# A decoder block's head loop written out with its small tasks at other places, and attention's output split as it leaves PSUM

## The chip, the cores and the metric

The kernel runs on one core of one Trainium2 chip. The metric is the device time of one execution in microseconds. All sizes below are in float32 unless a tile is named as fp32r, the form in which the large matmuls read their operands.

## What is computed

The block takes x of 256 tokens by 2048 channels. Cut to what matters here:

```python
xn = rmsnorm(h, mix_norm_g)
proj = xn @ w_in                       # 2048 x 9728: q, k, v; q_h, f_h, i_h, og_h; two gates
o_a = sliding_window_sink_attention(q_a, k_a, v_a, sinks)   # 16 heads of 64, window 128
o_h = hgrn2_recurrence(q_h, f_h, i_h, lb)                   # 8 heads of 128, gated recurrence
o_h = rmsnorm(o_h, hgrn_norm_g) * silu(og_h)
merged = sigmoid(g0) * (o_a @ w_br_attn) + sigmoid(g1) * (o_h @ w_br_hgrn)
h = h + merged @ w_out
h = h + hierarchical_moe(rmsnorm(h, moe_norm_g), ...)       # 32 experts, 2 for each token
return rmsnorm(h, final_norm_g)
```

## The kernel before

**Large products.** Every dense product up to w_out is made of three fp32r matmuls, high x high, high x low and low x high, with 128 x 128 activations as weights of TensorE and 512 columns of the weight matrix streaming (`project`, L799 to L801). A *unit* is 4 blocks of 128 rows of a weight matrix by 512 columns, 1 MB. There are four unit slots. For each unit SyncE loads it as it is (w_raw), ScalarE copies it into its high part (`split_hi`, w_hi, L567), VectorE subtracts to get the low part (`split_lo`, w_lo, L1144), and TensorE uses it. One *k-step* is one block of 128 rows: 2 token blocks x 3 matmuls = 6 matmuls. A unit slot is loaded again once TensorE has used the unit in it (`unit_used`). The activations have a high and a low part too (act_hi, act_lo).

**Order of the program.** Twelve units for attention's q, k and v; then a loop over eight *heads*, each with 8 units: four for the q, f, i and output gate columns of HGRN head i (into PSUM pair[0], k-steps 0 to 15), four for 512 columns of the gates (into pair[1], k-steps 16 to 31, written KD + k with KD = 16). Then four chunks of the two branch projections (`branch_chunk`), four of w_out, the router, and 32 experts in groups of four.

**Small tasks.** Inside a head's k-steps TensorE also runs two attention heads and one HGRN head, as tasks behind a given k-step (the table `tasks`). Attention: transposes of q and k (a_transpose, L831), scores (L840, L841), transposes of the probabilities (a_probT, L850), values (L857 to L859). HGRN: transposes of q and f (h_transpose, L866), level products 0 to 8 (h_level, L886 for levels 0 to 6, L881 and L876 for 7 and 8), h_values (L896 to L898), and the output's transposes (h_outT, L903). Between them VectorE and ScalarE do the softmax, the level arithmetic (L1232 to L1237), the masks (L1246), the reduction (L1254 to L1260), and the RMS norm with its root (L1124 to L1129) and row scaling (L1270). The places before are

```python
tasks = {2: [a_transpose], 3: [a_scores], 9: [a_probT], 11: [a_values],
         KD + 1: [h_transpose], KD + 3: [h_level(0), h_level(1)], KD + 4: [h_level(2)],
         KD + 5: [h_level(3)], KD + 6: [h_level(4)], KD + 7: [h_level(5)],
         KD + 8: [h_level(6)], KD + 9: [h_level(7)], KD + 11: [h_level(8)],
         KD + 12: [h_values]}
```

and h_outT comes after the last k-step of the head. All engines work their own instructions in the order of the program; they meet at semaphores only. So on VectorE and ScalarE a split stands in line with a head's small work: lo(u) and hi(u) in `head` say where (lo(8) and lo(9) are units 0 and 1 of the next head).

**After the loop.** oT holds attention's and HGRN's outputs, 8 blocks each. Before the first branch chunk ScalarE copies all 16 blocks into act_hi in four pieces (`o_split_hi`, L609) and VectorE subtracts into act_lo (L1279); the chunk's unit u waits for piece u. The head loop and the loop over branch chunks are loops of the program on each engine (Fori), with waits (`settle`) ahead of addresses that depend on the loop's count.

Of the kernel before, what the change touches and what calls it, by code (L numbers as in the profile page):

```python
# [40 lines left out]
KS = 8  # L41
# [88 lines left out]
def settle(eng, sem):  # L130

    eng.wait_ge(sem, 16 * 3)
# [6 lines left out]
def hybrid_block(nc, x, w_in, attn_sinks, hgrn_lb_logits, hgrn_norm_g, w_br_attn, w_br_hgrn, w_out,  # L141
# [3 lines left out]
    with ctx:  # L145
# [30 lines left out]
        norm_g = sb("norm_g", [P, D])  # L176
        qa = sb("qa", [P, TB, W_ATT])
        kv = sb("kv", [P, TB, 2 * KV])
# [3 lines left out]
        m_hi = another_name("m_hi", [P, KD, T], o_at)  # L182
        oaT, ohT = oT[:, 0:HEADS, :], oT[:, HEADS:KD, :]
        hT = actT
        cst = sb("cst", [P, K_END])
        sinks = sb("sinks", [P, 2 * HEADS])
# [109 lines left out]
        oaT_done = sem("oaT_done")  # L296
# [74 lines left out]
        wr = qa[:, :, :].rearrange("p a n -> p (a n)")[:, 0:KD * NR].rearrange("p (k n) -> p k n", k=KD)  # L371
        br = kv[:, 0, 0:NR]
# [14 lines left out]
        wo_k = w_out[0].rearrange("(k p) n -> p k n", p=P)  # L387
        w1_p = w1[0].rearrange("e (p k) f -> e p k f", p=P)
        w3_p = w3[0].rearrange("e (p k) f -> e p k f", p=P)
        w1_k = w1[0].rearrange("e (k p) f -> e p k f", p=P)  # L390
        w3_k = w3[0].rearrange("e (k p) f -> e p k f", p=P)
# [159 lines left out]
        def _(act):  # L551
# [50 lines left out]
            def o_split_hi(g):  # L602

                if g == 0:
                    act.wait_ge(unit_used, N_UNITS)
                    act.wait_ge(oaT_done, HEADS)
                if g == 2:
                    act.wait_ge(ohT_done, HEADS + ONE)
                nc.scalar.activation(act_hi[:, 4 * g:4 * g + 4, :], oT[:, 4 * g:4 * g + 4, :], ACT.Copy).then_inc(o_hi_ready, 1)  # L609

            def head(i, last):
# [4 lines left out]

                act.wait_ge(qkT_ready, i + 1 + ONE)
                act.wait_ge(score_ready, i + ONE)
                nc.scalar.activation(qkT, bank_t.rearrange("p (a t) -> p a t", a=2), ACT.Copy).then_inc(qkT_copied, 1)
                hi(2)  # L620
                hi(3)
                act.wait_ge(max_ready, i + 1)
                for h in range(2):
# [5 lines left out]
                hi(4)  # L629
                act.wait_ge(probT_ready, i + 1)  # L630
                act.wait_ge(oT_ready, i + ONE)
                nc.scalar.activation(probT[:, 0, :], bank_t[:, 0:3 * P], ACT.Copy).then_inc(probT_copied, 1)
                nc.scalar.activation(probT[:, 1, :], bank_o[:, 0:3 * P], ACT.Copy).then_inc(probT_copied, 1)
                act.wait_ge(oT_ready, i + 1 + ONE)
                settle(act, c_in)
                nc.scalar.activation(oaT[:, bass.ds(i, 1), :].rearrange("p a t -> p (a t)"), four[:, 0, 0:T], ACT.Copy)\
                    .then_inc(oaT_done, 1)
                hi(5)
# [6 lines left out]
                act.wait_ge(ho_ready, i + ONE)  # L645
                nc.scalar.activation(irow, pair[0][:, :, 2 * HW:3 * HW], ACT.Copy).then_inc(pair0_act, 1)
                hi(6)
                act.wait_ge(qfT_ready, i + 1)
                act.wait_ge(level_mm, i * 9 + ONE)
                nc.scalar.activation(qT, bank_t[:, 0:T], ACT.Copy, scale=Q_SCALE).then_inc(qT_copied, 1)  # L650
                hi(7)
                hi(8)
                act.wait_ge(level_mm, i * 9 + 9 + ONE)
                nc.scalar.activation(crossT, bank_t[:, 0:P], ACT.Copy).then_inc(cross_copied, 1)
                hi(9)
                act.wait_ge(ho_ready, i + 1 + ONE)
                for b in range(TB):
                    mean_square(b, es[:, b, 0:HW], bank_o[:, b * HW:(b + 1) * HW], HW, 4).then_inc(ho_sq, 1)
                if last:
                    o_split_hi(0)  # L660
                    o_split_hi(1)
                act.wait_ge(ohT_ready, i + 1)
                settle(act, c_in)
                nc.scalar.activation(ohT[:, bass.ds(i, 1), :].rearrange("p a t -> p (a t)"), bank_t[:, 0:T], ACT.Copy)\
                    .then_inc(ohT_done, 1)

                act.wait_ge(unit_used, i * HU + (N_PRO + HU))
                settle(act, c_in)
                nc.scalar.activation(gates[:, :, bass.ts(i, CH)], pair[1][:, :, :], ACT.Tanh, scale=0.5)\
                    .then_inc(pair1_act, 1)  # L670
            with act.Fori(0, HEADS - 1) as i:
                head(i, False)
# [846 lines left out]
```

## Time and profile before

| | us |
|---|---|
| median of 3 runs (1716.33 to 1716.86) | 1716.34 |
| the profiled execution | 1717.33 |
| its span, first to last instruction | 1715.4 |
| head loop, 93.9 to 550.5 | 456.6 |
| branch and output projections, 550.5 to 745 | 194.5 |
| router and experts, 745 to the end | 970.4 |

Over the span TensorE's matmuls are busy for 1323.3 us (77%), weight loads for 906.5 (53%), VectorE for 571.9 (33%), ScalarE for 365.1 (21%). These are means over stages with different limits: in the page's slices the DMA engines are busy 4 to 6 tenths in the head loop and 9 tenths or more in the second half, and TensorE 9 tenths in the first half and 5 to 8 in the second. A busy TensorE is shown with modelled ends: a 512-column matmul is drawn 0.39 us long, while the next one starts 0.23 us after it. Distances between starts are therefore the better measure.

### The profile page before, as it was taken

To read this page: it belongs to the slowest core of one execution; us is meant where nothing else is said; L and a number is where in the kernel's file an instruction comes from. 1 tells how busy PE (TensorE), PEld (TensorE's weight loads), DVE (VectorE), ACT (ScalarE), POOL (GpSimd) and SP (SyncE) were. 2 spreads that over 40 slices of the span, in tenths; PEclk is the share of its full clock that TensorE was granted. 3 is DMA by queue.
4 is the path that set the end of the run, shared out by engine and by line. 5 is a ranking of instruction groups with operands and counts; after the bars stand their busy time and mean duration, and the time that the engine had idled before them with its cause. 6 is when DMAs were issued, how large, how long until landed. Compare 5 with 4: busy or idle time off the path is not lost.

```text
span 1715.4 us, 23510 instructions
## 1 busy us (share of the span) xinstructions
PE 1323.3 (77%) x9374; PEld 906.5 (53%) x9374; DVE 571.9 (33%) x943; ACT 365.1 (21%) x496; POOL 10.8 (1%) x44
## 2 busy tenths in 40 slices
PE   5999999999999999976585575774765855756744
PEld 4877777777777888862252252442432522523522
DVE  6356575657567555430010110100100201102003
ACT  3443334333434333310000000010010100000100
POOL 0000000000000000000000000000000000000000
PEclk9999999999999999988898898897987988988977
DMA  6554445444544657769999999999999999999995
GB/s 235 187 171 140 147 147 155 138 147 147 158 137 145 194 181 266 270 247 406 425 418 425 429 402 428 426 417 426 424 416 426 429 424 427 426 427 426 414 428 209
DMA packets 150185, 526.93 MB, mean 307 GB/s; under 512 B 11136, under 2 KB 76944, under 8 KB 116496
## 3 DMA queue, kind: packets, MB, share of 16 engines
q1 hardware_dynamic: 145136, 524.09, 77.6%
q10 hardware_dynamic: 5024, 2.49, 0.5%
q8 instruction: 18, 0.29, 0.1%
q14 instruction: 7, 0.06, 0.0%
HBM read 524.46 MB, written 2.10 MB: 307 GB/s over the span
## 4 chain that ended last, share of the span: by engine, by line
PE 51%; DMA 31%; DVE 7%; issue 5%; ACT 4%; SPq 1%; DVEq 0%; ACTq 0%
DMA wslot<-in_w 29%; PE pair L1040 10%; PE pair L799 9%; PE pair L801 8%; PE pair L800 8%; PE four L1016 7%; PE four L1070 3%; PE pair L1058 3%; ACT w_hi L567 2%; DMA wslot<-in_w_in 2%; DVE w_lo L1144 1%; ACT gates L737 1%; DMA norm_g<-in_mix_norm_g 1%; DVE wslot L1188 1%; SPq L452 0%
## 5 line engine op out<-in xcount | busy, mean ns | idle before, releaser
L1040 PE MATMUL pair<-wslot,gates 128*32 128x256 f32 x4096 | 318.2, 479 | 237.1 <-DMA wslot<-in_w 219.6
L1040 PEld LDWEIGHTS pair<-wslot,gates 128*32 128x32 f32 x4096 | 178.6, 137 | 381.0 <-issue 334.4
L1144 DVE TENSOR_TENSOR w_lo<-wslot,w_hi 128x2048 fp32r<-128x2048 f32 x108 | 247.1, 2289 | 177.0 <-ACT w_hi L567 176.9
L799 PE MATMUL pair<-w_hi,act_hi 128*128 128x512 f32 x736 | 301.4, 409 | 2.6 <-issue 1.7
L801 PE MATMUL pair<-w_hi,act_lo 128*128 128x512 f32 x736 | 289.2, 393 | 0.0
L800 PE MATMUL pair<-w_lo,act_hi 128*128 128x512 f32 x736 | 288.4, 392 | 0.0
L567 ACT ACTIVATE w_hi<-wslot 128x2048 fp32r<-128x2048 f32 x108 | 205.6, 1913 | 182.1 <-DMA wslot<-in_w_in 84.5
L1430 DVE SCALAR_TENSOR_TENSOR oT<-oT,pair 128x128 f32<-128x128 f32 x32 | 9.2, 288 | 638.3 <-ACT oT L747 638.3
L799 PEld LDWEIGHTS pair<-w_hi,act_hi 128*128 128x128 f32 x736 | 139.0, 189 | 36.9 <-issue 7.3
L801 PEld LDWEIGHTS pair<-w_hi,act_lo 128*128 128x128 f32 x736 | 138.7, 188 | 30.8
L800 PEld LDWEIGHTS pair<-w_lo,act_hi 128*128 128x128 f32 x736 | 139.3, 189 | 25.4
L1058 PE MATMUL pair<-wslot,oT 128*32 128x512 f32 x1024 | 121.8, 603 | 33.7 <-ACT oT L749 18.6
L1016 PE MATMUL four<-oT,gates 128*128 128x128 f32 x512 | 116.0, 389 | 10.4 <-DVE oT L1402 8.8
L1016 PEld LDWEIGHTS four<-oT,gates 128*128 128x128 f32 x512 | 112.9, 311 | 19.6 <-DVE resid L1440 14.6
L747 ACT ACTIVATE oT<-pair 128x128 f32<-128x128 f32 x32 | 8.9, 278 | 477.4 <-PE pair L1040 477.4
L1434 DVE COPY gates<-pair 32x512 f32<-32x512 f32 x64 | 44.2, 691 | 170.9 <-PE pair L1058 169.9
L1058 PEld LDWEIGHTS pair<-wslot,oT 128*32 128x32 f32 x1024 | 32.1, 110 | 100.4 <-issue 65.8
L752 ACT ACTIVATE gates<-pair 32x512 f32<-32x512 f32 x64 | 37.6, 587 | 148.3 <-PE pair L1058 147.5
L1070 PE MATMUL four<-gates,oT 128*128 128x512 f32 x128 | 56.8, 597 | 13.1 <-DVE gates L1434 13.1
L737 ACT ACTIVATE gates<-four 128x1024 f32<-128x1024 f32 x16 | 16.4, 1024 | 211.8 <-PE four L1016 211.8
L1440 DVE TENSOR_TENSOR resid<-resid,four 128x512 f32<-128x512 f32 x64 | 44.1, 689 | 19.7 <-PE four L1070 19.7
L799 PE MATMUL pair<-w_hi,m_hi 128*128 128x512 f32 x128 | 50.2, 392 | 0.0
(200 smaller groups left out, 782.4 us busy)
## 6 DMA issues: line engine op xcount, KB each, us to landing
wslot<-in_w SPq DMA_DIRECT2D x192, 2048.0 KB, 19.3
wslot<-in_w_in SPq DMA_DIRECT2D x44, 1024.0 KB, 5.1
wslot<-in_w_in SPq DMA_DIRECT2D x128, 256.0 KB, 3.5
wslot<-in_w_out SPq DMA_DIRECT2D x16, 1024.0 KB, 5.1
wslot<-in_w_br_attn SPq DMA_DIRECT2D x8, 1024.0 KB, 5.0
wslot<-in_w_br_hgrn SPq DMA_DIRECT2D x8, 1024.0 KB, 5.1
resid<-in_x SPq DMA_DIRECT2D x4, 1024.0 KB, 7.7
result<-resid SPq DMA_DIRECT2D x4, 512.0 KB, 2.8
```

The lines of the kernel that those rows point to most:

```text
L567: nc.scalar.activation(w_hi[:, u % UNITS], w_raw[:, u % UNITS], ACT.Copy).then_inc(hi_ready, 1)
L752: nc.scalar.activation(yg[q * SL:(q + 1) * SL, c * CH:(c + 1) * CH], yp[c * SL:(c + 1) * SL, :], ACT.Copy).then_inc(yg_act, 1)
L799: nc.tensor.matmul(dst[:, b, :], xh, wh, start=(k == first), stop=False)
L800: nc.tensor.matmul(dst[:, b, :], xh, wl, start=False, stop=False)
L801: last = nc.tensor.matmul(dst[:, b, :], xl, wh, start=False, stop=(k == end - 1))
L1016: last = nc.tensor.matmul(flat4[:, k * P:(k + 1) * P], hn_rows[:, b, :, k], gh[:, b, :], start=(b == 0), stop=(b == TB - 1))
L1040: last = nc.tensor.matmul(hp[c * SL:(c + 1) * SL, 0:2 * P], xg[:, kk, q * SL:(q + 1) * SL], wslot[:, 2 * half:2 * half + 2, k * CH + c * P ...
L1058: last = nc.tensor.matmul(yp[c * SL:(c + 1) * SL, :], ghT[:, k * SL:(k + 1) * SL], slot_w2(4 + k // 2)[:, k % 2, c * CH:(c + 1) * CH], sta ...
L1070: nc.tensor.matmul(four[:, c, :], swT[:, b * P:(b + 1) * P], yg[:, c * CH:(c + 1) * CH], start=True, stop=True).then_inc(back_ready, 1)
L1144: nc.vector.tensor_tensor(w_lo[:, u % UNITS], w_raw[:, u % UNITS], w_hi[:, u % UNITS].bitcast(F32), ALU.subtract)\
L1434: nc.vector.tensor_copy(yg[q * SL:(q + 1) * SL, c * CH:(c + 1) * CH], yp[c * SL:(c + 1) * SL, :])\
L1440: nc.vector.tensor_tensor(h_c, h_c, four[:, c, :], ALU.add).then_inc(scattered, 1)
```

## The change

The head loop is written out for its eight heads on every engine but SyncE and GpSimd, and the branch chunks' loop on ScalarE and VectorE; addresses become constants and the `settle` waits go. The small tasks stand at other k-steps, and h_values and h_outT of a head move into the next head's k-steps 2 and 6 (for the last head, the first branch chunk's). ScalarE's and VectorE's order follows: gate tanh, squares and output copy of head i - 1 stand between the first splits of head i (`gate_tanh`, `hgrn_squares`, `hgrn_out`, `hgrn_rows`), and the splits inside a head stand elsewhere. Attention's output leaves PSUM as a high part (oa_hi, in the place of oT's first half) and a low part (oa_lo, in the place of qa) in each head, so that `o_split_hi` and `o_split_lo` handle only HGRN's eight blocks. The merged activations' high part stays in the same memory, with its blocks' places turned by eight (m_place). The score and value products of the two halves are issued in turns. The router's weights get a place of their own.

```diff
-            with pe.Fori(0, HEADS) as i:
+            def small_tasks(i):
...
-                    for h in range(2):
-                        r = slice(h * DH, (h + 1) * DH)
+                    half = [slice(h * DH, (h + 1) * DH) for h in range(2)]
+                    for h, r in enumerate(half):
                         nc.tensor.matmul(four[:, h, 0:P], qkT[r, 0, 0:P], qkT[r, 1, 0:P], start=True, stop=True)
+                    for h, r in enumerate(half):
                         last = nc.tensor.matmul(four[:, h, P:3 * P], qkT[r, 0, P:T], qkT[r, 1, :], start=True, stop=True)
...
+                    o = [four[h * DH:(h + 1) * DH, 0, :] for h in range(2)]
                     for h in range(2):
...
+                        nc.tensor.matmul(o[h][:, P:T], vs[:, 0, :], probT[:, h, P:2 * P], start=True, stop=False)
+                    for h in range(2):
+                        nc.tensor.matmul(o[h][:, P:T], vs[:, 1, :], probT[:, h, 2 * P:3 * P], start=False, stop=True)
+                    for h in range(2):
+                        last = nc.tensor.matmul(o[h][:, 0:P], vs[:, 0, :], probT[:, h, 0:P], start=True, stop=True)
...
-                            pe.wait_ge(oaT_done, i + 1)
+                            pe.wait_ge(oa_lo_ready, i + 1)
...
+                return ({7: [a_transpose], 9: [a_scores], 15: [a_probT], KD + 1: [a_values],
+                         KD + 3: [h_transpose], KD + 5: [h_level(0), h_level(1)], KD + 7: [h_level(2)],
+                         KD + 8: [h_level(3)], KD + 9: [h_level(4)], KD + 11: [h_level(5)],
+                         KD + 12: [h_level(6)], KD + 13: [h_level(7)], KD + 15: [h_level(8)]},
+                        {2: [h_values], 6: [h_outT]})
+
+            later = {}
+            for i in range(HEADS):
+                tasks, after = small_tasks(i)
...
                         project(pair[u // CU], u, k)
+                        for task in later.get((u // CU) * KD + k, ()):
+                            task()
                         for task in tasks.get((u // CU) * KD + k, ()):
                             task()
-                h_outT()
+                later = after
...
                     if first:
-                        pe.wait_ge(o_lo_ready, u + 1)
                         if u == 0:
+                            pe.wait_ge(oa_lo_ready, HEADS)
...
+                        if u >= CU // 2:
+                            pe.wait_ge(o_lo_ready, u - CU // 2 + 1)
```

ScalarE's and VectorE's order in head i, after the change:

```python
# ScalarE
if i:
    gate_tanh(i - 1)
hi(2)
if i:
    hgrn_squares(i - 1)
hi(3)
if i:
    hgrn_out(i - 1)
# copy of qkT; hi(4); exponentials; hi(5); copies of probT; tanh of es; irow
act.wait_ge(oT_ready, i + 1 + ONE)
nc.scalar.activation(oa_hi[:, i, :], four[:, 0, 0:T], ACT.Copy).then_inc(oa_hi_ready, 1)
# hi(6); copy of qT; hi(7), hi(8), hi(9); copy of crossT
# VectorE
lo(2)
if i:
    hgrn_rows(i - 1)      # wait for the squares, root, row scaling into oh
lo(3)
# masks and maxima; lo(4); scaling of the probabilities; lo(5); qrow, orow, lbs
dve.wait_ge(oa_hi_ready, i + 1)
nc.vector.tensor_tensor(oa_lo[:, :, i * P:(i + 1) * P], ...).then_inc(oa_lo_ready, 1)
# fT, qp, kq; lo(6); levels 1 to 3; lo(7); levels 4 to 6; masks; level 7
lo(8)
# reduction into hatt
lo(9)
```

The first branch chunk has ScalarE's order gate_tanh(7), split 2, hgrn_squares(7), o_split_hi(2), split 3, hgrn_out(7), o_split_hi(3), and VectorE's split 2, hgrn_rows(7), o_split_lo(2), split 3, o_split_lo(3).

## Rows read from the trace of the kernel before

**Rows 1.** The page, part 4: the chain that ended last, shares by line.
```profile
DMA wslot<-in_w 29%; PE pair L1040 10%; PE pair L799 9%; PE pair L801 8%; PE pair L800 8%; PE four L1016 7%; PE four L1070 3%; PE pair L1058 3%; ACT w_hi L567 2%; DMA wslot<-in_w_in 2%; DVE w_lo L1144 1%; ACT gates L737 1%; DMA norm_g<-in_mix_norm_g 1%; DVE wslot L1188 1%; SPq L452 0%
```
**Rows 2.** Windows view, head loop: length, busy by engine, PEclk, DMA share, GB/s.
```profile
93.90:550.50 456.60, 432.73 (x2369) 333.65 (x2367) 287.10 (x538) 179.62 (x259) 10.55 (x40) 1.00 0.48 148
```
**Rows 3.** Waits of PE, head loop: us in total, times, longest.
```profile
PE four L903 <- DVE wslot L1270: 8.4, 8, 1.3
PE four L886 <- DVE wslot L1237: 7.3, 16, 0.8
```
**Rows 4.** Timeline of PE in three heads: start, us, line, operation, idle before.
```profile
103.48 0.39 PE L799 MATMUL pair<-w_hi,act_hi 128*128 128x512 f32 x1
...
108.69 0.39 PE L801 MATMUL pair<-w_hi,act_lo 128*128 128x512 f32 x1
109.79 0.87 PE L850 MATMUL four<-cst,wslot 128*128 128x128 f32 x6 [0.71 <-DVE wslot L1201]
110.42 0.47 PE L799 MATMUL pair<-w_hi,act_hi 128*128 128x512 f32 x1
...
113.36 0.43 PE L857 MATMUL four<-wslot 128*64 128x128 f32 x2
...
113.64 0.32 PE L857 MATMUL four<-wslot 128*64 128x128 f32 x1
...
122.54 0.39 PE L801 MATMUL pair<-w_hi,act_lo 128*128 128x512 f32 x1
...
123.13 0.48 PE L799 MATMUL pair<-w_hi,act_hi 128*128 128x512 f32 x1
...
130.00 0.40 PE L801 MATMUL pair<-w_hi,act_lo 128*128 128x512 f32 x1
...
130.71 0.50 PE L799 MATMUL pair<-w_hi,act_hi 128*128 128x512 f32 x1
...
131.97 0.40 PE L801 MATMUL pair<-w_hi,act_lo 128*128 128x512 f32 x1
132.74 0.45 PE L886 MATMUL four<-wslot 128*64 128x64 f32 x8 [0.37 <-DVE wslot L1237]
133.12 0.50 PE L799 MATMUL pair<-w_hi,act_hi 128*128 128x512 f32 x1
...
137.77 0.50 PE L799 MATMUL pair<-w_hi,act_hi 128*128 128x512 f32 x1
...
262.95 0.39 PE L801 MATMUL pair<-w_hi,act_lo 128*128 128x512 f32 x1
...
265.02 0.49 PE L799 MATMUL pair<-w_hi,act_hi 128*128 128x512 f32 x1 [0.23 <-issue]
...
547.72 0.39 PE L801 MATMUL pair<-w_hi,act_lo 128*128 128x512 f32 x1
...
550.51 0.50 PE L799 MATMUL pair<-w_hi,act_hi 128*128 128x512 f32 x1 [0.95 <-DVE act_lo L1279]
```
**Rows 5.** Timeline of DVE in the first head, the same columns.
```profile
103.19 1.14 DVE L1188 TENSOR_TENSOR wslot<-four,cst 128x384 f32<-128x384 f32 x2
...
140.57 1.75 DVE L1254 TENSOR_REDUCE norm_g<-norm_g 128x128 f32<-128x896 f32 x1
...
142.82 0.61 DVE L1260 TENSOR_TENSOR wslot<-wslot,norm_g 64x128 f32<-64x128 f32 x2
144.99 2.29 DVE L1144 TENSOR_TENSOR w_lo<-wslot,w_hi 128x2048 fp32r<-128x2048 f32 x1 [1.56 <-ACT w_hi L567]
...
149.62 0.61 DVE L1270 SCALAR_TENSOR_TENSOR wslot<-four,stat,wslot 128x128 f32<-128x128 f32 x2
```
**Rows 6.** Windows view: behind the head loop, and in the output projection.
```profile
551.00:555.00 4.00, 4.00 (x13) 3.10 (x12) 2.95 (x3) 4.00 (x5) 0.00 (x0) 0.59 0.40 155
...
676.00:699.00 23.00, 23.00 (x109) 19.16 (x108) 11.52 (x6) 10.27 (x10) 0.00 (x0) 1.00 0.54 183
```
**Rows 7.** DMA issues: engine, operation, count, KB each, median us to landing.
```profile
wslot<-in_w_in SPq DMA_DIRECT2D x128, 256.0 KB, 3.5
```

More of the change, by code:

```diff
@@ L652, in head @@
                 hi(8)
+                hi(9)
                 act.wait_ge(level_mm, i * 9 + 9 + ONE)
                 nc.scalar.activation(crossT, bank_t[:, 0:P], ACT.Copy).then_inc(cross_copied, 1)
[L655 to L672, printed above, removed]
-            head(HEADS - 1, True)
+            for i in range(HEADS):
+                head(i)
+            gate_tanh(HEADS - 1)
+            split_hi(2, later_loaded(0, 2))
+            hgrn_squares(HEADS - 1)
             o_split_hi(2)
+            split_hi(3, later_loaded(0, 3))
+            hgrn_out(HEADS - 1)
             o_split_hi(3)
@@ L698, in _ @@
             act.dma_start(br[:, NG:NR], b_router_expert[0:1, :].to_broadcast([P, NE])).then_inc(r_in, 16)
-            with act.Fori(1, NC) as c:
+            for c in range(1, NC):
                 branch_chunk(c, False)
@@ L792, in _, with x_parts, o_parts, m_parts @@
             transpose_rows(gates, 0)
[L793 removed]
+            def x_parts(k, b):
+                t = slice(b * P, (b + 1) * P)
+                return act_hi[:, k, t], act_lo[:, k, t]
+            def o_parts(k, b):
+                t = slice(b * P, (b + 1) * P)
+                if k < HEADS:
+                    return oa_hi[:, k, t], oa_lo[:, b, k * P:(k + 1) * P]
+                return act_hi[:, k, t], act_lo[:, k, t]
+            def m_parts(k, b):
+                return o_hi[:, m_place(k), b * P:(b + 1) * P], m_lo[:, b, D + k * P:D + (k + 1) * P]
+            def project(dst, u, k, parts=x_parts, first=0, end=KD):
                 wh, wl = w_hi[:, u % UNITS, k % KU, :], w_lo[:, u % UNITS, k % KU, :]
                 for b in range(TB):
[L797 to L798 removed]
+                    xh, xl = parts(k, b)
                     nc.tensor.matmul(dst[:, b, :], xh, wh, start=(k == first), stop=False)
@@ L946, in branch_chunk @@
                     for k in range(u * KU, (u + 1) * KU):
-                        project(pair[u // 2], u, k, first=u // 2 * KS, end=u // 2 * KS + KS)
+                        project(pair[u // 2], u, k, o_parts, first=u // 2 * KS, end=u // 2 * KS + KS)
+                        if first:
+                            for task in later.get(k, ()):
+                                task()
                     if u == 0 and not first:
@@ L1184, in head @@
                 lo(2)
+                if i:
+                    hgrn_rows(i - 1)
+                lo(3)
                 dve.wait_ge(staged, i * 5 + 5)
@@ L1305, in _ @@
             merge_chunk(0, True)
-            with dve.Fori(1, NC) as c:
+            for c in range(1, NC):
                 merge_chunk(c, False)
```

136 lines of the change are left out of this document (68 added, 68 removed).

## The prediction

> **What bounds the kernel now.** I read the page's chain of work first, then the stages cut into windows, then what TensorE waited for, then TensorE's and VectorE's rows in order of time. The chain's lines show two regimes: the experts' stage follows its weights from DRAM (wslot<-in_w 29% of the span), everything before follows the three matmul lines L799 to L801, 8 to 9% each [rows 1]. The stretch that the change rewrites is the head loop, from 93.90 to 550.50 us: 456.6 us with TensorE busy for 432.7 by the modelled ends, at granted clock 1.00, and DMA at 0.48 [rows 2]. So TensorE is the bound there, in two parts: matmuls and waits.
>
> The matmuls come 0.2265 us apart (23 starts between 103.48 and 108.69 [rows 4]). A head has 8 units x 24 = 192 of them, 43.5 us, against 456.6 / 8 = 57.1 us per head. The other 13.6 us are the small tasks and what TensorE waits for inside them. I cost a task as the distance from the last projection matmul before it to the first one after it, less 0.2265. The profile's own idle figure is smaller, because it starts at a modelled end (0.39 us after a start) and not at the next possible start.
>
> **What the change removes.** Four transposes without a wait cost 123.13 - 122.54 - 0.23 = 0.36 us [rows 4]; that is my floor for transposes, 0.09 each.
>
> Probability transposes (L850, six): 110.42 - 108.69 - 0.23 = 1.50 us against a floor of 0.55 [rows 4]. They wait for VectorE's last scaling. VectorE needs 109.79 - 103.19 = 6.6 us from its first mask to their start, one weight split of 2.29 us included [rows 4, 5], and it starts late, because a split of the next unit lies ahead of the masks. Scores and transposes stay six k-steps apart (9 to 15 instead of 3 to 9), 36 x 0.2265 = 8.2 us. The split that delayed the masks is now ahead of the scores by several steps, so 6.6 us fit with 1.5 to spare. Gain 0.95 x 8 = 7.6 us.
>
> Output transposes (L903, two), at the head's very end: 265.02 - 262.95 - 0.23 = 1.84 us, floor 0.18 [rows 4]. Seven heads: 11.6 us. The last one runs into the split of the whole output: 550.51 - 547.72 - 0.23 = 2.56 us, floor 0.18, 2.4 us. These tasks move to k-step 6 of the next head (of the first branch chunk for the last head), h_values to k-step 2. In sum 14.0 us; the waits view has 8.4 us of it as idle time [rows 3]. The chunk's first matmul no longer waits for a split of all sixteen blocks: attention's eight are split head by head, HGRN's are wanted eight k-steps later.
>
> Level products (L886, groups of eight): unwaited 130.71 - 130.00 - 0.23 = 0.48 us, waited 133.12 - 131.97 - 0.23 = 0.92 us, where the profile counts 0.37 us idle [rows 4], so its figure is 0.07 short. It has 16 such waits, 7.3 us [rows 3]: 7.3 + 16 x 0.07 = 8.4 us. They come where a split lies between two rounds of level arithmetic and the next group is one k-step away. In the new order the one split inside (after level 3) is followed by a distance of two steps (KD+9 to KD+11). A round of level arithmetic takes under 1.4 us, since the group between 130.00 and 130.71 is unwaited one k-step (1.36) behind its predecessor [rows 4]; I estimate 1.0. From group 3's end VectorE needs 1.0 + 2.29 + 1.0 = 4.3 us; TensorE arrives after 3 x 1.36 + 0.48 = 4.6 us. All 8.4 us go.
>
> Value products: six matmuls per half, and the second half starts 0.28 us behind the first, 113.64 against 113.36, each at its own columns of the array [rows 4]. Written in turns, the halves start together: 0.28 x 8 = 2.2 us. The Trainium skill (TensorEngine Tiling (Array Packing), Theoretical Speedup) says that output widths of 64 or less can go up to 2x as fast; by that the task would lose half, not a quarter, for 2.5 us more in all. No row here shows the halves starting together. The score products get the same edit, and I cost it at nothing, bounded by nothing and by half of what four transposes take (0.2 x 8 = 1.5 us); their halves are two by two on different rows already.
>
> The clock: behind the 2.8 us hole at 548 us the granted clock is 0.59 on average from 551 to 555 us [rows 6], partly the 1.2 GHz level. Without the hole 4.0 x 0.41 = 1.6 us come back.
>
> Sum of what goes: 7.6 + 14.0 + 8.4 + 2.2 + 1.6 = 33.8 us.
>
> **What it adds.** The subtraction into oa_lo (256 columns on VectorE, some 0.4 us) and the copy into oa_hi (as before, into another type) lie ahead of the level arithmetic, beside two k-steps of matmuls. What I fear is VectorE's order at the turn of a head. Anchor: the first matmul behind level group 6, 137.77 us [rows 4]. New distance from there to the next head's first matmul: three k-steps (4.08), level 7 (0.36) and level 8 (0.18), three refills of 0.1: 4.9 us, so 142.7. VectorE meanwhile does level 6, the masks and level 7 until 140.57, and then the split for that very unit (2.29): 142.9 [rows 5]. TensorE waits 0.2 us. Behind it follow hatt (140.57 to 143.43 now, 2.9), two splits (4.5) and the root with the row scaling (149.62 + 0.61 - 144.99 - 2.29 = 2.95) [rows 5]: 142.9 + 10.3 = 153.2. TensorE reaches the output transposes after seven steps (9.5), h_values (0.6) and refills: 142.9 + 10.3 = 153.2. They meet; 0 to 0.5 us of wait, I take none. Cost 0.2 x 8 = 1.6 us. ScalarE has hgrn_out behind the third unit's copy; a_transpose, which needs it, is a k-step later. SyncE's issues keep order and conditions; a weight unit still has three units of time to land, a 256 KB piece takes 3.5 us [rows 7]. The GpSimd staging waits for later tasks, but so do its readers. The loops over branch chunks written out, the dropped waits on constants and the router weights in a place of their own touch nothing TensorE waits for: nothing, either way. After 555 us I expect the same times, shifted.
>
> Net 33.8 - 1.6 = 32.2 us. The profiled execution took 1717.33 us for a span of 1715.4, 1.0 above the runs' median of 1716.34. Its own time becomes 1685.1, the median 1684.1.
>
> **Rivals.**
> A, the waits move instead of going. Per head the turn chain on VectorE has no slack; if I misjudge it by a split (2.29 us), each output transpose waits that long: 8 x 2.2 = 18 us, 1702; by a third of one, 1690. For: the two sides meet within 0.1 us in my sum. Against: every term is a measured duration. Chance 0.17 for 1690 to 1702.
>
> B, written-out code must be loaded. Seven more copies of a head's code reach TensorE, ScalarE and VectorE, and an engine that outruns its code stands. Place: once or more per head on TensorE's queue. The nearest transfer is a 256 KB piece at 3.5 us [rows 7]; it makes the kernel slower once 33.8 - 1.6 + 3.4 = 35.6 us are lost, ten exposed loads; two per head after the first cost 49 us, 1733. Against: the output projection is written out in the kernel before too, and from 676 to 699 us TensorE is busy for 23.00 of 23.00 us [rows 6]. Chance 0.04. The Trainium skill (Runtime: NRT & Kernel Launch, Instruction fetch mechanics) has the next block of straight code fetched while the current one runs, and a taken branch as what stalls; by it written-out code costs nothing and the loop's turn gains; what a turn may hold is in my 14.0 us already. The trace agrees in the first point, with the 23.00 us above.
>
> C, the expert stage takes the gain back. If the weights' transfers there had run ahead of TensorE, the end would stay: 1716. Against: their first loads are queued on SyncE behind the last output projection unit and wait for units that TensorE has used, so they shift with it. Chance 0.04, 1700 to 1716.
>
> D, more gain: the products run fully side by side (2.5 + 1.5 us), TensorE never waits at the turn (1.6), and short level waits that the profile does not count go too (some 1 us). 1684.1 - 6.6 = 1677.5. Chance 0.10 for under 1679.
>
> **How the numbers follow.** Forecast 0.65 for 1679 to 1690, A 0.17, B 0.04, C 0.04, D 0.10. The range goes from D's end less 2 us for the expert stage's own waits, 1676, to the middle of A, 1697; beyond it lie the rest of A, B, C and a bit of D, near 0.18. A measurement of this kernel tells 0.2% (3.4 us) from no change. Slower is B, 0.03; within 0.2% the rest of B and part of C, 0.03; faster 0.94.
>
> **What would show it.** Right: the head's period falls from 57.1 to about 53.2 us; the waits of probability transposes, level groups and output transposes (L850, L886 and L903 before) for VectorE nearly vanish; a wait of 0.2 us for w_lo stands at each head's first matmul; no fall of the clock between 500 and 600 us; the stages from the second branch chunk on keep their lengths within 1 us. Wrong: the output transposes or the level groups still wait over 0.5 us (A), idle time put down to issue within heads (B), a longer stage after the output projection (C). My forecast fails most easily by the turn chain.

## The result, and the profile after

The changed kernel takes 1685.99 us (median of 4 runs, 1684.12 to 1687.15), the kernel before 1716.49 us (median of 4, the three shown ahead and one more); the ratio is 0.9821, 95% interval 0.9808 to 0.9833, some 30.5 us less. The profiled execution took 1684.12 us, its span is 1682.2 us. I had forecast 1684.1 us, and 1676 to 1697 as range.

The windows of the changed kernel, cut where the same stages begin and end: length, busy time of PE, PEld, DVE, ACT and POOL, granted clock, DMA share, GB/s.

```profile
93.90:519.50 425.60, 423.62 (x2360) 332.14 (x2359) 281.63 (x527) 176.42 (x252) 10.55 (x40) 1.00 0.51 159
519.50:701.20 181.70, 181.68 (x833) 150.82 (x834) 103.01 (x76) 71.73 (x58) 0.00 (x0) 1.00 0.64 222
701.20:727.70 26.50, 18.23 (x86) 13.88 (x87) 14.65 (x56) 4.08 (x8) 0.00 (x0) 0.74 0.67 278
727.70:1682.20 954.50, 613.36 (x5774) 344.90 (x5774) 124.87 (x246) 74.89 (x153) 0.00 (x0) 0.86 0.98 411
```

The first line answers to [rows 2]: the head loop took 456.6 us with 432.7 busy, now 425.6 with 423.6. The gap between length and busy time has shrunk from 23.9 to 2.0 us. The branch and output projections, cut in the same way, took 182.4 us before and take 181.7; the router 26.5 and 26.5; the experts 956.0 and 954.5.

The waits of TensorE in the head loop of the changed kernel are one line, where [rows 3] had 8.4 and 7.3 us and the same view of the kernel before has another 5.5 us for the probability transposes and 1.7 us at the turns of the loop. First two lines of the kernel before, then the changed one.

```profile
PE four L850 <- DVE wslot L1201: 5.5, 8, 0.7
PE pair L799 <- issue: 1.7, 7, 0.3
```

```profile
PE pair L821 <- DVE w_lo L1180: 2.0, 8, 0.3
```

The last matmul of the output projection is the better mark for the change, since nothing behind it was touched. First the kernel before, then the changed one: start, us, line, operation.

```profile
732.53 0.39 PE L801 MATMUL pair<-w_hi,m_lo 128*128 128x512 f32 x1
```

```profile
700.78 0.39 PE L823 MATMUL pair<-w_hi,m_lo 128*128 128x512 f32 x1
```

31.75 us earlier. The remaining 1.5 us between the two spans (33.2) arose in the expert stage, and I put them down to its spread: in the twelve profiles of this study the time from this mark to the span's end lies between 979.8 and 984.1 us, and it does not follow the edits.

TensorE's timeline of the changed kernel shows the tasks as they answer to [rows 4]: probability transposes, value products, the turn of a head, output transposes.

```profile
116.69 0.39 PE L823 MATMUL pair<-w_hi,act_lo 128*128 128x512 f32 x1
116.92 0.81 PE L873 MATMUL four<-cst,wslot 128*128 128x128 f32 x6
117.49 0.48 PE L821 MATMUL pair<-w_hi,act_hi 128*128 128x512 f32 x1
...
120.42 0.44 PE L880 MATMUL four<-wslot 128*64 128x128 f32 x4
120.69 0.39 PE L882 MATMUL four<-wslot 128*64 128x128 f32 x4
120.91 0.39 PE L884 MATMUL four<-wslot 128*64 128x128 f32 x4
...
145.03 0.39 PE L823 MATMUL pair<-w_hi,act_lo 128*128 128x512 f32 x1
145.25 0.38 PE L901 MATMUL four<-wslot 128*128 128x128 f32 x2
145.87 0.47 PE L821 MATMUL pair<-w_hi,act_hi 128*128 128x512 f32 x1 [0.23 <-DVE w_lo L1180]
...
476.27 0.39 PE L823 MATMUL pair<-w_hi,act_lo 128*128 128x512 f32 x1
476.50 0.38 PE L928 MATMUL four<-cst,wslot 128*128 128x128 f32 x2
476.63 0.48 PE L821 MATMUL pair<-w_hi,act_hi 128*128 128x512 f32 x1
```

The probability transposes cost 117.49 - 116.69 - 0.23 = 0.57 us (1.50 before), the output transposes 0.14 us (1.84), both without a wait. The value products come in fours: the two halves run together and their three steps follow each other. The one thing that grew is the turn: 145.87 - 145.03 - 0.23 = 0.62 us from the last matmul of a head to the first of the next, with level product 8 between. That matmul waits for w_lo of the next unit.

VectorE's timeline behind that wait, in the changed kernel: level 6's arithmetic, the masks, level 7's, the split, the reduction.

```profile
140.75 0.29 DVE L1281 TENSOR_TENSOR wslot<-wslot 128x128 f32<-128x128 f32 x1 [1.15 <-PE four L911]
...
141.59 1.28 DVE L1295 TENSOR_TENSOR norm_g<-four,cst 128x448 f32<-128x448 f32 x2
142.79 0.28 DVE L1281 TENSOR_TENSOR wslot<-wslot 128x128 f32<-128x128 f32 x1
143.11 0.29 DVE L1286 TENSOR_TENSOR wslot<-wslot 128x128 f32<-128x128 f32 x1
143.44 2.29 DVE L1180 TENSOR_TENSOR w_lo<-wslot,w_hi 128x2048 fp32r<-128x2048 f32 x1
145.64 1.76 DVE L1304 TENSOR_REDUCE norm_g<-norm_g 128x128 f32<-128x896 f32 x1
```

The split ends at 145.73, and the matmul starts at 145.87.

### The profile page after: what moved, and what is told of

Its sections match the earlier page's. It is cut to its first block, busy times and chain, and to the rows that moved or that the text cites. A ratio compares the mean times of both kernels' runs of the same rounds, so it can differ in the third digit from the quotient of the medians.

```text
span 1682.2 us, 22633 instructions
## 1 busy us (share of the span) xinstructions
PE 1311.3 (78%) x9374; PEld 903.5 (54%) x9374; DVE 572.2 (34%) x949; ACT 363.2 (22%) x494; POOL 10.8 (1%) x44
## 4 chain that ended last, share of the span: by engine, by line
PE 61%; DMA 30%; DVE 5%; issue 2%; ACT 1%; SPq 1%; DVEq 0%; ACTq 0%
DMA wslot<-in_w 30%; PE pair L821 12%; PE pair L823 11%; PE pair L822 11%; PE pair L1076 10%; PE four L1052 7%; PE four L1106 3%; PE pair L1094 3%; DVE w_lo L1180 1%; PE four L911 1%; ACT gates L747 1%; DMA norm_g<-in_mix_norm_g 1%; DVE norm_g L1295 1%; SPq L490 0%; PE pair L1018 0%
## 5 line engine op out<-in xcount | busy, mean ns | idle before, releaser
L821 PE MATMUL pair<-w_hi,act_hi 128*128 128x512 f32 x672 | 274.7, 409 | 1.8 <-DVE w_lo L1180 1.8
L823 PE MATMUL pair<-w_hi,act_lo 128*128 128x512 f32 x672 | 263.3, 392 | 0.0
L822 PE MATMUL pair<-w_lo,act_hi 128*128 128x512 f32 x672 | 262.4, 391 | 0.0
L821 PEld LDWEIGHTS pair<-w_hi,act_hi 128*128 128x128 f32 x672 | 126.4, 188 | 32.5 <-issue 6.9
L823 PEld LDWEIGHTS pair<-w_hi,act_lo 128*128 128x128 f32 x672 | 126.4, 188 | 27.9
L822 PEld LDWEIGHTS pair<-w_lo,act_hi 128*128 128x128 f32 x672 | 126.8, 189 | 22.9
L821 PE MATMUL pair<-w_hi,o_hi 128*128 128x512 f32 x192 | 75.6, 394 | 0.2 <-DVE w_lo L1180 0.2
L822 PE MATMUL pair<-w_lo,o_hi 128*128 128x512 f32 x192 | 74.7, 389 | 0.0
## 6 DMA issues: line engine op xcount, KB each, us to landing
wslot<-in_w SPq DMA_DIRECT2D x192, 2048.0 KB, 19.2
```

Source lines behind the costliest of these rows:

```text
L821: nc.tensor.matmul(dst[:, b, :], xh, wh, start=(k == first), stop=False)
L822: nc.tensor.matmul(dst[:, b, :], xh, wl, start=False, stop=False)
L823: last = nc.tensor.matmul(dst[:, b, :], xl, wh, start=False, stop=(k == end - 1))
```

## The experiments

All times of a run are set beside the kernel before on the same chip; to compare runs with each other I use the mark above (the last matmul of the output projection), which lies ahead of the expert stage's spread.

**The changed kernel again.** No edit.

> The changed kernel once more, as the yardstick for the others of this job and for the spread of its runs (1684.1 to 1687.2 us so far, with 0.5 us for the kernel before). My theory puts 31.8 us of the gain ahead of the expert stage (last matmul of the output projection 732.5 us before, 700.8 us after) and calls the rest chance of the expert stage: this profile should have that matmul at 700.8 within 0.3 us again, whatever its end. The rival, that the written-out code or its loading varies from run to run, would move the 700.8 by 1 to 3 us.

Measured: 1684.79 us (1683.91 to 1685.68), ratio 0.9820 (0.9805 to 0.9834). The mark stands at 700.81 us, 0.03 from the first profile. The head loop repeats to a few hundredths of a microsecond, and the written-out code adds no variation of its own. The kernel before spread from 1713.1 to 1719.7 us beside it, more than the changed one.

**Only the writing-out.** The kernel before, with Python's loops for the program's:

```diff
-            with pe.Fori(0, HEADS) as i:
+            for i in range(HEADS):
...
-            with act.Fori(0, HEADS - 1) as i:
+            for i in range(HEADS - 1):
...
-            with dve.Fori(0, HEADS) as i:
-                chain.enter(i, 40)
-                head(i)
-            chain.leave(HEADS)
+            for i in range(HEADS):
+                head(i)
```

> The kernel before with its head loop written out on TensorE, ScalarE and VectorE and nothing else changed. My theory: the loop's turn is hidden in the wait of the output transposes, so at most 0.3 us a head, 0 to 2 us faster, 1714.5 to 1716.5 us; the waits of L850, L886 and L903 stay at about 5.5, 7.3 and 8.4 us. Rival 'the loop itself cost time': a large part of the 30.5 us, under 1706 us. Rival 'code loading costs': slower than 1720 us, with idle time put down to issue.

Measured: 1711.98 us (1709.84 to 1715.54), ratio 0.9973 (0.9961 to 0.9984), 4.6 us faster: more than my 0 to 2, far from the rival's 10. The timeline of PE in this kernel, at the turn of a head:

```profile
205.12 0.39 PE L801 MATMUL pair<-w_hi,act_lo 128*128 128x512 f32 x1
206.50 0.44 PE L903 MATMUL four<-cst,wslot 128*128 128x128 f32 x2 [1.00 <-DVE wslot L1270]
206.70 0.48 PE L799 MATMUL pair<-w_hi,act_hi 128*128 128x512 f32 x1
```

and the same place in the kernel before:

```profile
207.59 0.44 PE L903 MATMUL four<-cst,wslot 128*128 128x128 f32 x2 [1.04 <-DVE wslot L1270]
208.26 0.49 PE L799 MATMUL pair<-w_hi,act_hi 128*128 128x512 f32 x1 [0.23 <-issue]
```

The wait for VectorE's rows is the same 1.0 us, but the next matmul comes 0.20 us behind the transposes' start and not 0.67. So 0.47 us of the 1.84 us that I had booked as a wait were the turn of TensorE's loop, behind a wait at which its queue had run empty. This run writes out the loops of three engines at once; that it is TensorE's own turn I take from the profile, which puts the idle time there to issue and to no other engine. The probability transposes also cost less, 1.29 to 1.32 us in all heads but the first, instead of 1.39 to 1.50, a mean of 0.16 us less; why, I leave open. Together 7 x 0.47 + 8 x 0.16 = 4.6 us. This profile's mark is at 729.60, only 2.9 us earlier, because one level group of the third head waited 2.2 us for a weight that came late, and the clock fell behind it:

```profile
246.91 1.91 ACT L567 ACTIVATE w_hi<-wslot 128x2048 fp32r<-128x2048 f32 x1 [6.79 <-DMA wslot<-in_w_in]
```

```profile
249.31 0.40 PE L801 MATMUL pair<-w_hi,act_lo 128*128 128x512 f32 x1
251.93 0.70 PE L886 MATMUL four<-wslot 128*64 128x64 f32 x8 [2.23 <-DVE wslot L1237]
```

**TensorE's loop kept, in the changed kernel.** Heads 1 to 7 as a loop on TensorE alone:

```diff
-            later = {}
-            for i in range(HEADS):
+            def one_head(i, later):
                 tasks, after = small_tasks(i)
...
-                later = after
+
+            one_head(0, {})
+            with pe.Fori(1, HEADS) as i:
+                one_head(i, small_tasks(i - 1)[1])
+            later = small_tasks(HEADS - 1)[1]
```

> The changed kernel with heads 1 to 7 as a loop of the program on TensorE only; its small tasks, their places and the other engines are the changed kernel's. In the kernel before, the first matmul behind the output transposes comes 0.69 us after their start; with the loop written out and nothing else it comes 0.20 us after. Theory 1, the turn of TensorE's loop costs that 0.49 us by itself: 7 x 0.49 = 3.4 us more, last matmul of the output projection at 704.2 us. Theory 2, the turn only costs where TensorE's queue has run empty at it (as behind the wait for the output transposes), and with matmuls queued it is hidden: 700.8 to 701.2 us; since the turn has a wait of 0.5 us for VectorE here, something between can come out too.

Measured: 1686.23 us, ratio 0.9824 (0.9809 to 0.9840). The mark is at 701.67; this profile reaches the first head's q and k transposes at 105.56 us where the changed kernel has 104.46, so from there to the mark it takes 596.11 us against 596.32. The turn costs nothing, and theory 2 fits. This run alone does not tell what hides it, since a wait for w_lo follows the turn here (the gap at the turn of a head is 0.53 us against 0.62). The loop over the branch chunks does: TensorE keeps it in both kernels, and no wait stands at its turn. The changed kernel's timeline, last matmul of one chunk and first of the next:

```profile
564.76 0.39 PE L823 MATMUL pair<-w_hi,act_lo 128*128 128x512 f32 x1
564.99 0.39 PE L821 MATMUL pair<-w_hi,o_hi 128*128 128x512 f32 x1
```

0.23 us, as between any two. So with matmuls queued the turn is hidden, and it was exposed where TensorE had waited just ahead of it. With the output transposes away from the loop's end, the writing-out is worth nothing on TensorE.

**Halves in sequence.** The score and value products in the old order:

```diff
                     for h, r in enumerate(half):
                         nc.tensor.matmul(four[:, h, 0:P], qkT[r, 0, 0:P], qkT[r, 1, 0:P], start=True, stop=True)
-                    for h, r in enumerate(half):
                         last = nc.tensor.matmul(four[:, h, P:3 * P], qkT[r, 0, P:T], qkT[r, 1, :], start=True, stop=True)
...
                     for h in range(2):
                         nc.tensor.matmul(o[h][:, P:T], vs[:, 0, :], probT[:, h, P:2 * P], start=True, stop=False)
-                    for h in range(2):
                         nc.tensor.matmul(o[h][:, P:T], vs[:, 1, :], probT[:, h, 2 * P:3 * P], start=False, stop=True)
-                    for h in range(2):
                         last = nc.tensor.matmul(o[h][:, 0:P], vs[:, 0, :], probT[:, h, 0:P], start=True, stop=True)
```

> The changed kernel with the score and value products in the old order. My theory: the value products take 1.17 us again instead of 0.90 us, the scores stay at 0.95 us, 8 x 0.27 = 2.2 us slower than the changed kernel ahead of the expert stage. The rival, that the order on TensorE is rearranged anyway and the 0.27 us came from the new place: no difference in the task's length.

Measured: 1688.67 us (1687.11 to 1690.07), ratio 0.9844 (0.9825 to 0.9862). The mark is at 703.44, 2.7 us later. The value products' distance between projection matmuls is 1.17 us in all eight heads against 0.90 in the changed kernel, the scores' 0.95 us in both. In this kernel the second half starts 0.27 us behind the first again:

```profile
120.61 0.43 PE L879 MATMUL four<-wslot 128*64 128x128 f32 x2
...
120.88 0.32 PE L879 MATMUL four<-wslot 128*64 128x128 f32 x1
```

So the order in the program decides, 8 x 0.27 = 2.2 us; the scores' new order did nothing. The Trainium skill's up to twofold speedup (TensorEngine Tiling (Array Packing), Theoretical Speedup) would have given 0.58 us; the measured 0.90 is a quarter off, since the halves ran beside each other for most of the time already.

**Level groups one step apart.**

```diff
-                         KD + 3: [h_transpose], KD + 5: [h_level(0), h_level(1)], KD + 7: [h_level(2)],
-                         KD + 8: [h_level(3)], KD + 9: [h_level(4)], KD + 11: [h_level(5)],
-                         KD + 12: [h_level(6)], KD + 13: [h_level(7)], KD + 15: [h_level(8)]},
+                         KD + 3: [h_transpose], KD + 5: [h_level(0), h_level(1)], KD + 6: [h_level(2)],
+                         KD + 7: [h_level(3)], KD + 8: [h_level(4)], KD + 9: [h_level(5)],
+                         KD + 10: [h_level(6)], KD + 11: [h_level(7)], KD + 13: [h_level(8)]},
```

> The changed kernel with level groups 2 to 8 one k-step apart (KD + 6 to KD + 11, and KD + 13), VectorE's order untouched. My theory: group 5 waits about 1.1 us and group 2 about 0.2 us for the split ahead of their arithmetic, 8 x 1.3 = 10.4 us lost, while the turn of the head has two steps more and its wait (0.48 us a head) goes, 3.8 us won: about 6.6 us slower than the changed kernel. The rival, that the places only move waits around and the sum stays: within 1 us of the changed kernel.

Measured: 1685.79 us (1684.82 to 1688.66), ratio 0.9827 (0.9809 to 0.9846). The mark is at 702.01, 1.2 us later, of which 1.0 us lies ahead of the head loop (its first matmul at 94.61 us, 93.57 in the changed kernel). The rival was right and my 6.6 us wrong. PE's waits and one wait in the timeline of this kernel:

```profile
PE four L911 <- DVE wslot L1286: 3.1, 8, 0.4
```

```profile
136.99 0.45 PE L911 MATMUL four<-wslot 128*64 128x64 f32 x8 [0.39 <-DVE wslot L1286]
```

Group 5 costs 0.94 us instead of 0.48 in each head, and the turn 0.14 instead of 0.62: 0.46 lost, 0.48 won, a period of 53.40 us against 53.39. My 1.1 us for group 5 rested on an estimate of 1.0 us for a round of level arithmetic. The rows show 0.8 us (140.75 to 141.59 in the changed kernel), and two rounds enter, which explains 0.4 of the 0.64 us that I was off; the rest I leave open, as well as why group 2 lost 0.02 us and not 0.2. But the two waits are not one wait that moves: the next run takes both away.

**Level groups one step earlier.** Two steps kept for the split inside, one step more at the turn:

```diff
-                         KD + 3: [h_transpose], KD + 5: [h_level(0), h_level(1)], KD + 7: [h_level(2)],
-                         KD + 8: [h_level(3)], KD + 9: [h_level(4)], KD + 11: [h_level(5)],
-                         KD + 12: [h_level(6)], KD + 13: [h_level(7)], KD + 15: [h_level(8)]},
+                         KD + 3: [h_transpose], KD + 5: [h_level(0), h_level(1)], KD + 6: [h_level(2)],
+                         KD + 7: [h_level(3)], KD + 8: [h_level(4)], KD + 10: [h_level(5)],
+                         KD + 11: [h_level(6)], KD + 12: [h_level(7)], KD + 14: [h_level(8)]},
```

> The changed kernel with level groups 2 to 8 one k-step earlier (KD + 6, 7, 8, 10, 11, 12, 14), so that the split of unit 3 still has two steps and the turn of the head gets one more. My theory: in the kernel with the groups two steps earlier and one apart the turn's gap fell from 0.62 to 0.14 us a head and group 5 lost 0.46; here both stay away, 8 x 0.48 = 3.8 us less ahead of the expert stage: last matmul of the output projection at 697.0 instead of 700.8 us, 1681 to 1682 us. The rival, that TensorE's time is conserved and the wait comes up elsewhere (output transposes or q and k transposes): 700 to 701 us as before.

Measured: 1681.52 us (1680.60 to 1681.95, 5 runs), ratio 0.9793 (0.9779 to 0.9806): faster than both kernels, though its interval just touches the one of the changed kernel's second measurement (0.9805 to 0.9834); the mark settles it. Windows view of the head loop, and the mark:

```profile
93.90:516.20 422.30, 422.30 (x2361) 331.69 (x2360) 282.62 (x527) 177.56 (x251) 10.50 (x40) 1.00 0.51 160
```

```profile
697.37 0.39 PE L823 MATMUL pair<-w_hi,m_lo 128*128 128x512 f32 x1
```

TensorE's waits in the head loop are none: 422.30 of 422.30 us are busy. The mark is 3.4 us earlier (I expected 3.8), and the first head's transposes stand at 104.46 as in the changed kernel. The period is 52.95 us.

**Masks behind the split.** VectorE's order at the turn:

```diff
-                    if lv == LEVELS - 1:
-
-                        for b in range(TB):
-                            ins = nc.vector.tensor_tensor(lev[:, :, b * HB:(b + 1) * HB], levh[:, :, b * HB:(b + 1) * HB],
-                                                          lev_mask, ALU.mult)
...
                 lo(8)
+                for b in range(TB):
+                    ins = nc.vector.tensor_tensor(lev[:, :, b * HB:(b + 1) * HB], levh[:, :, b * HB:(b + 1) * HB],
+                                                  lev_mask, ALU.mult)
...
```

> The changed kernel with VectorE's level masks (1.2 us) put behind level 7's arithmetic and the split of the next head's first unit. My theory: TensorE's wait at each head's first matmul is for that split, whose end comes 0.4 us earlier net (level 7's arithmetic then waits some 0.8 us for TensorE): the gap of 0.62 us there falls to about 0.2, 8 x 0.4 = 3.4 us faster ahead of the expert stage, unless the output transposes, behind the same chain, start to wait: they have 0.5 us of room and lose about 0.8, so up to 8 x 0.3 = 2.4 us is given back. Net 1 to 3 us faster. The rival, that the wait at the turn is for something else (ScalarE's gate tanh or the copy of the part): no change.

Measured: 1691.48 us (1690.34 to 1692.61), ratio 0.9860 (0.9845 to 0.9875), the mark at 707.99: 7.2 us slower than the changed kernel, where I expected 1 to 3 us faster. VectorE's timeline of this kernel, and the two waits that stand for TensorE:

```profile
142.49 0.29 DVE L1281 TENSOR_TENSOR wslot<-wslot 128x128 f32<-128x128 f32 x1 [1.21 <-PE four L906]
142.82 0.29 DVE L1286 TENSOR_TENSOR wslot<-wslot 128x128 f32<-128x128 f32 x1
143.15 2.29 DVE L1180 TENSOR_TENSOR w_lo<-wslot,w_hi 128x2048 fp32r<-128x2048 f32 x1
145.35 1.27 DVE L1295 TENSOR_TENSOR norm_g<-four,cst 128x448 f32<-128x448 f32 x2
```

```profile
PE four L928 <- DVE wslot L1221: 4.0, 8, 0.5
PE pair L821 <- DVE w_lo L1180: 1.8, 8, 0.2
```

In the changed kernel the masks (1.2 us) stand exactly in the time in which VectorE would wait for level product 7 (1.21 us here). Taking them out of that gap frees nothing for the split: the turn still costs 0.60 us. They now lie on the chain behind it, and the output transposes cost 0.83 to 0.87 us a head instead of 0.14: 8 x 0.71 = 5.7 of the 7.2 us. Most of the rest stands at the second unit of each head, whose split (lo(9)) is behind the masks in VectorE's queue too. It is done at 151.90 us (149.61 + 2.29), and the timeline of TensorE's weight loads has, in this kernel:

```profile
151.95 0.19 PEld L821 LDWEIGHTS pair<-w_hi,act_hi 128*128 128x128 f32 x1 [0.41 <-DVE w_lo L1180]
```

The matmul with it comes 0.37 us behind its predecessor and the next one 0.34 us behind it, together 0.25 us a head more than in the changed kernel, 2.0 us in all.

**Masks behind the split, rows first.** The same, and

```diff
-                lo(2)
                 if i:
                     hgrn_rows(i - 1)
+                lo(2)
...
-            split_lo(N_UNITS + 3, 2)
             hgrn_rows(HEADS - 1)
+            split_lo(N_UNITS + 3, 2)
```

> The same, and the row scaling of the HGRN output (root and rows) ahead of the split of unit 2 in the next head. My theory: the output transposes get 2 us of room and no wait, so all 3.4 to 3.8 us at the turns are won: 1681 to 1683 us. The split of unit 2 then ends about 10.7 us after the head's first matmul and is wanted at 12. The rival: the split of unit 2 comes late, and 1 us a head is lost, 8 us slower.

Measured: 1687.82 us (1687.23 to 1689.16), ratio 0.9837 (0.9824 to 0.9851), the mark at 703.16, 2.4 us behind the changed kernel. The output transposes are back at 0.14 us, which confirms that VectorE's queue ahead of them was their wait. The turn is at 0.60 us as in the run before. The period is 53.60 us, 0.2 more than in the changed kernel: the 0.25 us at the second unit of each head are still there, since lo(9) stands behind the masks as before. The moved split of unit 2 costs nothing inside the loop (0.3 us once, behind it). Neither of my numbers came out.

**Attention split behind the loop.** The output stays whole in oT in each head, and both halves of the splitting come behind the loop:

```diff
-                nc.scalar.activation(oa_hi[:, i, :], four[:, 0, 0:T], ACT.Copy).then_inc(oa_hi_ready, 1)
+                nc.scalar.activation(oaT[:, i, :], four[:, 0, 0:T], ACT.Copy).then_inc(oa_hi_ready, 1)
...
+            o_split_hi(0)
+            o_split_hi(1)
             gate_tanh(HEADS - 1)
...
-                dve.wait_ge(oa_hi_ready, i + 1)
-                nc.vector.tensor_tensor(oa_lo[:, :, i * P:(i + 1) * P], four[:, 0, 0:T].rearrange("p (b t) -> p b t", b=TB),
-                                        oa_hi[:, i, :].bitcast(F32).rearrange("p (b t) -> p b t", b=TB), ALU.subtract)\
-                    .then_inc(oa_lo_ready, 1)
...
             for i in range(HEADS):
                 head(i)
...
+            o_split_lo(0)
+            o_split_lo(1)
             split_lo(N_UNITS + 3, 2)
...
-                        if u >= CU // 2:
-                            pe.wait_ge(o_lo_ready, u - CU // 2 + 1)
+                        pe.wait_ge(o_lo_ready, u + 1)
```

> The changed kernel with attention's output kept whole in each head and split behind the loop, in two pieces ahead of the first branch chunk; the other places stay. My theory: the first chunk's first matmul waits for a copy (1.0 us) and a subtraction (1.2 us) behind the last head's last matmul, 2.4 us instead of the 0.6 us it waits now, and perhaps the clock falls behind that hole for some us as it did in the kernel before (1.6 us): 2 to 4 us slower than the changed kernel. The heads themselves gain nothing from the missing subtraction (0.4 us on VectorE each), since it had room. The rival, that the subtraction inside the heads delays them: some 3 us faster in the head loop.

Measured: 1691.96 us (1690.57 to 1694.16), ratio 0.9865 (0.9850 to 0.9880), the mark at 708.99, 8.2 us later, twice the upper end of what I expected. The period is 53.35 us against 53.39: the subtraction inside the heads costs 0.04 us each at most, as I had it, and the rival's 3 us are not there. TensorE and VectorE behind the loop:

```profile
525.40 0.77 PE L824 MATMUL pair<-w_hi,act_hi 128*128 128x512 f32 x1 [6.51 <-DVE act_lo L1320]
```

```profile
518.89 1.69 DVE L1301 TENSOR_REDUCE norm_g<-norm_g 128x128 f32<-128x896 f32 x1
...
521.71 2.29 DVE L1181 TENSOR_TENSOR w_lo<-wslot,w_hi 128x2048 fp32r<-128x2048 f32 x1
523.92 2.35 DVE L1320 TENSOR_TENSOR act_lo<-oT,act_hi 128x1024 fp32r<-128x1024 f32 x2
```

The subtraction that the chunk waits for stood in VectorE's queue behind the last head's reduction and a split, 5 us of work that nobody wanted yet. The gap is 6.9 us instead of 0.62, 6.3 of the 8.2 us; another 2.3 us went behind it, where twelve matmuls came some 0.43 us apart, at the 1.2 GHz level. The second version puts it ahead of them:

```diff
                 lo(8)
+                if i == HEADS - 1:
+                    o_split_lo(0)
+                    o_split_lo(1)
```

> Attention's output split behind the loop, as in attention_split_late, but VectorE's two subtractions stand right behind the split of the next unit 0 and ahead of the last head's reduction. There the first chunk's first matmul waited 6.9 us, since the subtractions stood behind 2.9 us of reduction and a 2.2 us split. My theory: here it waits for a copy and a subtraction only, 2.3 to 2.6 us, and the clock may fall behind it (1.6 us) or not: last matmul of the output projection 1.8 to 3.6 us later than the changed kernel's 700.8, so 702.6 to 704.4. The rival, that splitting behind the loop costs the 8 us of the run before wherever it stands: 708 to 709.

Measured: 1689.40 us (1687.63 to 1693.83), ratio 0.9848 (0.9828 to 0.9868), the mark at 704.25, 3.5 us behind the changed kernel, at the upper end of my 702.6 to 704.4 (the first head's transposes are at 104.83, 0.4 us later for a reason of the start). The hole is 3.15 us and not 2.3 to 2.6, since ScalarE does level 8's copy first, and the clock stayed up:

```profile
522.29 0.47 PE L824 MATMUL pair<-w_hi,act_hi 128*128 128x512 f32 x1 [2.77 <-DVE act_lo L1320]
```

So the splitting as the output leaves PSUM is worth 3.2 us against the better of these two alternatives and 8 us against the other. It works because it takes a piece of 2 to 3 us off the one place where TensorE has nothing else to do.

## Why the prediction was right, and which terms were off

The terms as predicted, and as the distances between projection matmuls in the two profiles give them, summed over the eight heads:

| term | predicted, us | measured, us |
|---|---|---|
| probability transposes | 7.6 | 11.8 - 4.6 = 7.2 |
| output transposes | 14.0 | 15.8 - 1.1 = 14.7 |
| level groups | 8.4 | 28.3 - 19.2 = 9.1 |
| value products | 2.2 | 9.3 - 7.2 = 2.1 |
| clock behind the loop | 1.6 | 1.6 in these two profiles |
| the turn of a head | -1.6 | -8 x 0.48 = -3.9 |
| sum | 32.2 | 30.8 |

The mark moved by 31.75 us, so 1 us of it is in none of the terms. Set beside each other matmul by matmul, the two profiles differ by 0.2 us before the head loop begins, by 0.1 us in the score products, and by some 0.6 us in the loop's plain distances between projection matmuls and in the first ones behind a task; why the last are shorter I leave open. That the sum came so near owes something to luck: the turn took 2.3 us more than forecast, and the output transposes, the level groups and this 1 us gave 2.4 us more.

*Transposes and level groups.* The mechanism was right: TensorE waited because a split stood ahead of small work on VectorE, and the new places leave each of them the time it needs. The signs that I had named are there: the period fell from 57.1 to 53.39 us (I had 53.2), the three waits are gone, the clock stays up from 29 us to 711 us, the stages behind keep their lengths. The gain of the output transposes had one part that I had not told from the wait: 0.47 us a head was the loop's turn, shown by the kernel that only writes the loop out. I had put such a part inside the 14.0 us, so the sum did not suffer, but that the writing-out gives nothing is true only of the changed order. No run puts a single task back to its old place, so how the gain divides between the new places and VectorE's new order is not shown.

*The turn of a head* is the term that was mis-sized, 0.48 us for 0.2. Three small things add: the hand-over from VectorE's last write to TensorE's first read, 0.14 us (145.73 to 145.87), which I had left out; TensorE arriving 0.08 us sooner, as the level 8 product and its refills are shorter than I took them; and VectorE starting level 6 0.07 us later behind its group (140.18 to 140.75, against 0.50 us before). With two ends this close, each hundredth counts.

*The chain to the output transposes* was predicted to meet TensorE within 0.1 us; it meets it without a wait, with 0.5 us between the two (VectorE's rows at 155.12 to 155.73, the transposes at 156.21), 0.14 us of which a hand-over takes. The run with the masks moved shows how thin this is: 1.2 us more on VectorE cost 0.71 us a head. Rival A was therefore near.

*Rival B*, loading of code, did not come. The page's instruction queue moved 34 packets instead of 18, and TensorE shows no idle time put down to issue in the head loop. The Trainium skill (Runtime: NRT & Kernel Launch, Instruction fetch mechanics) has the cost of fetching straight code mostly hidden, and the trace agrees.

*Rival C*, the gain given back in the expert stage, did not come either: 956.0 and 954.5 us. *Rival D* was not reached, since the value products kept 0.90 us and the turn waited.

*The clock term* was right in this pair of profiles and is less firm than I wrote it, as the last section shows.

## What to carry to other kernels

Where one engine is the bound and its small tasks are served by others, read the start-to-start distance around each task and compare it with the same task where nothing waits; the excess is what a better place can win, and the profile's idle time is less than that. Then lay out the serving engine's queue from the row that releases it, with some 0.1 us for each hand-over (0.05 to 0.14 us here), before moving anything: a piece of work that fills a wait is free, and the same piece one place later lies on the path. When a wait stands just ahead of a loop's turn, the turn is exposed behind it; keep matmuls queued across it.

## What the runs showed of the hardware

The turn of TensorE's loop cost 0.47 us behind an empty queue (208.26 - 207.59 against 206.70 - 206.50) and nothing where matmuls were queued across it (564.99 - 564.76 = 0.23 us at the turn of the branch chunks; 596.11 us against 596.32 with seven turns at the heads, where a wait followed).

The granted clock does not follow from the length of a hole alone. Behind the 2.6 us that TensorE lost at the loop's end in the kernel before (2.8 from start to start, two transposes inside), it fell to 0.59 on average over 4 us [rows 6]; behind the same 2.6 us at the same place in the kernel that is only written out, and behind 3.2 us (the second split kernel), it stayed at 1.00; behind a group's 3.0 us in the written-out kernel, and behind 6.9 us (the first split kernel), it fell. The windows, in this order: second split kernel; written-out kernel behind the group, and behind its loop's end; first split kernel, at the 1.2 GHz level throughout.

```profile
522.50:526.50 4.00, 4.00 (x19) 3.26 (x19) 3.87 (x6) 1.94 (x2) 0.00 (x0) 1.00 0.31 121
```

```profile
251.00:255.00 4.00, 3.07 (x14) 2.48 (x15) 2.80 (x9) 0.00 (x0) 0.00 (x0) 0.59 0.44 129
549.80:553.80 4.00, 4.00 (x19) 3.29 (x18) 2.90 (x3) 4.00 (x5) 0.00 (x0) 1.00 0.38 147
```

```profile
526.00:530.00 4.00, 4.00 (x11) 3.13 (x10) 2.48 (x2) 0.00 (x0) 0.00 (x0) 0.50 0.00 0
```

Behind a hole of some 3 us the loss of clock was thus worth about 1.6 us in two of these places (4.0 x 0.41) and nothing in two others, and a forecast should carry it as a chance. What decides it is not shown.
